# Routing with a flag event of its own, and norms and residuals over two tiles, in a two-stack block kernel

## The diff under test

- Routing: the flag has its own event, which TensorE and ScalarE await in place of "slot"; VectorE makes the pick matrix before the expert ranks; the arms stand in the other order (the gathered arm is the If, the dense one the Else); the mean squares behind the experts stand inside both arms on TensorE; the first group's rows are gathered before the send.
- Norms: a new function at ScalarE squares a projection's output straight from PSUM and multiplies it by gain and gate as it copies it; VectorE's part is left with two operations over two tiles at a time; squares are taken two tiles at a time; the table load ahead of each inverse root is gone.
- First banks of the stages: two output tiles advance together with each input tile, in place of one after the other.
- Output: four transfers, each when its two tiles are ready.

```diff
 def feature_bank(w, m0, ncols, rhs, nk, bank, *events, norm=None):
-    for m in range(m0, min(m0 + 2, tiles)):
-        for k in range(nk):
-            if norm is not None and m == m0:
-                pe.wait_ge(*at("h", norm, k))
-            ins = pe.matmul(..., start=(k == 0), stop=(k == nk - 1))
+    ms, ks = range(m0, min(m0 + 2, tiles)), range(nk)
+    for m, k in [(m, k) for m in ms for k in ks] if norm is None else [(m, k) for k in ks for m in ms]:
+        if norm is None:
+            start = k == 0
+        else:
+            start = k == 0 and m == m0
+            pe.wait_ge(*at("h", norm, k))
+        ins = pe.matmul(..., start=start, stop=(k == nk - 1), skip_group_check=norm is not None)
...
 # gathered_experts, TensorE
+    pe.wait_ge(*at("h_tok", l))
     pe.wait_ge(*at("pick", l))
+    group_rows(0, 0, banks[6])
+    pe.wait_ge(*at("slot", l))
     send(0, banks[5])
-    group_rows(0, 0, banks[6])
     group_rows(0, 1, misc)
...
 # moe, TensorE (ScalarE and VectorE likewise turn their arms)
-    pe.wait_ge(*at("slot", l))
-    pe.wait_ge(*at("h_tok", l))
+    pe.wait_ge(*at("overflow", l))
     flag = pe.value_load(overflow[0:1, 0:1])
+    def arm_ends():
+        pe.sem_inc(PE.sem, n0 + top - PE.n)
+        PE.n = n0 + top
+        PE.mark(("experts", l))
+        mean_square(norm, range(KT), banks[2])
-    with pe.If(flag > 0):
+    with pe.If(flag < 1):
+        gathered_experts(l)
+        pe.wait_ge(*PE.now())
+        arm_ends()
+    with pe.Else():
         dense_experts(l)
         pe.wait_ge(*GATE_UP.now())
         pe.wait_ge(*DOWN.now())
-        pe.sem_inc(PE.sem, n0 + top - PE.n)
-    with pe.Else():
-        gathered_experts(l)
-        pe.wait_ge(*PE.now())
-        pe.sem_inc(PE.sem, n0 + top - PE.n)
-    mean_square(norm, range(KT), banks[2])
+        arm_ends()
...
 # VectorE, routing
-    ts(overflow[:, :], mo.cmb[:, 0, 0:1], 0.0, None, ALU.is_gt, None)
+    ts(overflow[:, :], mo.cmb[:, 0, 0:1], 0.0, None, ALU.is_gt, None, ("overflow", l))
...
     reduce(mo.slot[:, :, :], mo.rank[:, :, :], ALU.add)
+    for b in range(2):
+        ts(mo.pick[:, b, :], col("slot_no", 0, N_SLOTS), mo.slot[:, b, :], None, ALU.is_equal, None, *[("pick", l)] * b)
...
 # VectorE, residuals (the gain times the gate is now made earlier, in gated_gain)
-    for k in range(KT):
-        stt(y[:, k, :], y[:, k, :], col2[:, k:k + 1], rstd, ALU.mult, ALU.mult)
-        tt(x[:, k, :], x[:, k, :], y[:, k, :], ALU.add, ("x", n + 1, k))
+    inv = rstd.unsqueeze(1).broadcast_to([P, 2, T])
+    for g in range(4):
+        tiles = slice(2 * g, 2 * g + 2)
+        tt(y[:, tiles, :], y[:, tiles, :], inv, ALU.mult)
+        tt(x[:, tiles, :], x[:, tiles, :], y[:, tiles, :], ALU.add, ("x", n + 1, 2 * g), ("x", n + 1, 2 * g + 1))
...
 # ScalarE
 def inverse(n, bank):
-    logs()
     sc.wait_ge(*at("ms", n, KT - 1))
...
+def leave(n, y, m, bank, *events):
+    count = bank.shape[1]
+    act(squares[:, m:m + count, :], bank, ACT.Square, *[("sq", n, m + j) for j in range(count)])
+    sc.wait_ge(*at("gain", n))
+    for j in range(count):
+        act(y[:, m + j, :], bank[:, j, :], ACT.Identity, *(events if j == count - 1 else ()),
+            scale=small[:, 8 + m + j:9 + m + j])
...
 # project_out; the FFN's way out likewise, one tile at a time
-        copy(y[:, 2 * g:2 * g + 2, :], pairs(banks[g][:, :]), ("proj_copy", stage, g))
+        leave(n, y, 2 * g, pairs(banks[g][:, :]))
...
 # SyncE
-    sp.wait_ge(*at("finished"))
-    sp.dma_start(out, x.rearrange("p k t -> p (k t)")).then_inc(s_out, 16)
+    for g in range(4):
+        sp.wait_ge(*at("x", 13, 2 * g + 1))
+        sp.dma_start(out[:, 2 * g * T:(2 * g + 2) * T], ...).then_inc(s_out, 16)
```

More of the change, by code:

```diff
@@ L430, in feature_bank @@
                 tiles = -(-ncols // P)
-                for m in range(m0, min(m0 + 2, tiles)):
+                ms, ks = range(m0, min(m0 + 2, tiles)), range(nk)
+                for m, k in [(m, k) for m in ms for k in ks] if norm is None else [(m, k) for k in ks for m in ms]:
                     width = min(P, ncols - m * P)
-                    for k in range(nk):
-                        if norm is not None and m == m0:
-                            pe.wait_ge(*at("h", norm, k))
-                        ins = pe.matmul(bank[0:width, (m - m0) * T:(m - m0 + 1) * T], w[:, k, m * P:m * P + width],
-                                        rhs[:, k, :], start=(k == 0), stop=(k == nk - 1))
+                    if norm is None:
[3 more added lines that the diff above has]
+                        pe.wait_ge(*at("h", norm, k))
+                    ins = pe.matmul(bank[0:width, (m - m0) * T:(m - m0 + 1) * T], w[:, k, m * P:m * P + width], rhs[:, k, :],
+                                    start=start, stop=(k == nk - 1), skip_group_check=norm is not None)
                 ins.then_inc(*PE.tick(*events))
@@ L479, in in_halves @@
             def in_halves(l):
+                first = piece(("in", l, UNITS[0]), KT)
+                pe.wait_ge(*landed("in", l, UNITS[0]))
+                feature_bank(first, 0, 2 * P, h, KT, mix_bank(UNITS[0]), ("in", l, UNITS[0]), ("used", "in", l, UNITS[0]),
+                             norm=NORM_OF["mix", l])
+                yield
                 for n, u in enumerate(UNITS):
+                    if n == 0:
+                        continue
                     tokens = u in ("tok0", "tok1")
@@ L600, in head_mean @@
                               start=True, stop=True).then_inc(*PE.tick(("head_ms", l, n)))
-                project(4)
+                project(3)
                 project()
@@ L961, in moe @@
                 n0, up, down = PE.n, GATE_UP.n, DOWN.n
-                with pe.If(flag > 0):
+                norm = NORM_OF["moe", l] + 1
+                def arm_ends():
[7 more added lines that the diff above has]
+                    arm_ends()
+                ends = PE.n, GATE_UP.n, DOWN.n
+                PE.n, GATE_UP.n, DOWN.n = n0, up, down
+                with pe.Else():
                     dense_experts(l)
@@ L965, in moe @@
                     pe.wait_ge(*DOWN.now())
-                    pe.sem_inc(PE.sem, n0 + top - PE.n)
-                ends = GATE_UP.n, DOWN.n
-                PE.n, GATE_UP.n, DOWN.n = n0, up, down
-                with pe.Else():
-                    gathered_experts(l)
-                    pe.wait_ge(*PE.now())
-                    pe.sem_inc(PE.sem, n0 + top - PE.n)
[L973 to L976, removed]
-                mean_square(norm, range(KT), banks[2])
+                    arm_ends()
+                assert ends == (PE.n, GATE_UP.n, DOWN.n)
                 PE.mark(("end", "p", "moe", l))
@@ L1042, in gla @@
                 w_z = col("gla_w_z", 0, KT * GLA_RANK).rearrange("p (k n) -> p k n", k=KT)
+                first = piece(("gla_in", 0, 1), KT)
+                pe.wait_ge(*landed("gla_in", 0, 1))
                 for k in range(KT):
@@ L1046, in gla @@
                                     stop=(k == KT - 1))
-                ins.then_inc(*PE.tick(("gla_z",)))
+                    if k == KT - 1:
+                        ins.then_inc(*PE.tick(("gla_z",)))
+                    for m in range(2):
+                        last = pe.matmul(banks[0][:, m * T:(m + 1) * T], first[:, k, m * P:(m + 1) * P], h[:, k, :],
+                                         start=(k == 0 and m == 0), stop=(k == KT - 1), skip_group_check=True)
+                last.then_inc(*PE.tick(("gla_in", 0)))
                 pe.wait_ge(*at("gla_z_copy"))
@@ L1057, in in_halves @@
                     for u, i in enumerate(GLA_UNITS):
-                        if u < 0:
+                        if u < 1:
                             continue
@@ L1077, in gla @@
                 beside = in_halves()
-                for _ in range(2 * (4 - 0)):
+                for _ in range(2 * (4 - 1)):
                     next(beside)
@@ L1502, in chunk @@
                         ada(12 * (l + 1) + MOE_ADA.index(p), parts)
-                for b in range(2):
-                    ts(mo.pick[:, b, :], slots, mo.slot[:, b, :], None, ALU.is_equal, None, *[("pick", l)] * b)
                 sent(0, banks[5])
@@ L1620, in moe @@
                 reduce(mo.slot[:, :, :], mo.rank[:, :, :], ALU.add)
+                for b in range(2):
+                    ts(mo.pick[:, b, :], col("slot_no", 0, N_SLOTS), mo.slot[:, b, :], None, ALU.is_equal, None,
+                       *[("pick", l)] * b)
                 for b in range(2):
@@ L1633, in moe @@
                 n0, before_arms = V.n, ADA.n
-                with vec.If(flag > 0):
-                    dense_experts(l)
+                with vec.If(flag < 1):
+                    gathered_experts(l)
                     vec.wait_ge(*V.now())
@@ L1640, in moe @@
                 with vec.Else():
-                    gathered_experts(l)
+                    dense_experts(l)
                     vec.wait_ge(*V.now())
@@ L1651, in moe, with gated_gain, residual @@
```

(53 more changed lines are left out.)

7 lines of the change are left out of this document (2 added, 5 removed).

## The program it belongs to

```python
# first stack, each of 2 layers
h = rmsnorm(x, norm_mix_g[layer]) * (1.0 + sc_mix) + sh_mix
x = x + g_mix * token_mixer(h, ...)
h = rmsnorm(x, norm_ffn_g[layer]) * (1.0 + sc_ffn) + sh_ffn
x = x + g_ffn * hierarchical_moe(h, ...)
x = rmsnorm(x, final_norm_g)
# hierarchical_moe: the best of 4 groups for each token, the best 2 of its 8 experts
hid = silu(t @ w_gate[e]) * (t @ w_up[e]);  y += combine[t, e] * (hid @ w_down[e])
# second stack, each of 2 layers (RG, FFN; GLA, FFN)
h = rmsnorm(x, norm_g[i, 0]) * (1.0 + sc_m) + sh_m
x = x + gt_m * rmsnorm(mixer(h), norm_g[i, 1])
h = rmsnorm(x, norm_g[i, 2]) * (1.0 + sc_f) + sh_f
x = x + gt_f * rmsnorm(conv_ffn(h), norm_g[i, 3])
```

## The kernel as it stood

| what | before |
|---|---|
| time, median of 3 (lowest to highest) | 1816.22 us (1811.48 to 1817.03) |
| the profiled execution's own time / its span | 1814.21 us / 1812.4 us |
| mean granted TensorE clock, share of full speed | 0.964 |
| TensorE busy (matmul) | 1686.4 us, 93% |
| VectorE busy | 783.1 us, 43% |
| ScalarE busy | 428.0 us, 24% |
| output transfer, issue to landing, 1024 KB | 3.9 us |

### Profiler output for the unedited kernel

One profiled execution on the slowest core, in us unless ns is written; L12 is line 12 of the kernel. 1 busy time (PEld: TensorE's weight loads), 2 busy tenths in 40 slices (PEclk: granted clock), 3 DMA queues, 4 the chain that ended last, 5 costly groups with the idle time before them and its releaser, 6 DMA issues. The chain is left out here.

```text
span 1812.4 us, 18993 instructions
## 1 busy us (share of the span) xinstructions
PE 1686.4 (93%) x7420; PEld 1153.6 (64%) x7420; DVE 783.1 (43%) x1542; ACT 428.0 (24%) x680; POOL 20.1 (1%) x23
## 2 busy tenths in 40 slices
PE   4999879999989998899999898899998999899996
PEld 3767733333367677333333587688886768688885
DVE  5866442233137664332331348476642452333302
ACT  3234211111142343111110452322202222322200
POOL 0000000000000000000000000000000000000000
PEclk8999979999999998899999899999999999899998
DMA  9556539999942655499999355477674223243340
GB/s 401 210 219 268 209 138 389 420 421 421 421 178 93 255 232 209 181 396 419 422 421 423 150 209 214 180 303 311 271 302 182 93 93 139 77 155 140 105 150 24
DMA packets 54096, 446.31 MB, mean 246 GB/s; under 512 B 6256, under 2 KB 6256, under 8 KB 6384
## 3 DMA queue, kind: packets, MB, share of 16 engines
q1 hardware_dynamic: 54000, 445.00, 61.5%
HBM read 443.93 MB, written 1.05 MB: 246 GB/s over the span
## 5 line engine op out<-in xcount | busy, mean ns | idle before, releaser
L436 PE MATMUL bank<-normed,weight_ring 128*128 128x256 f32 x1664 | 365.8, 383 | 7.4 <-ACT normed L1816 7.4
L436 PEld LDWEIGHTS bank<-normed,weight_ring 128*128 128x128 f32 x1664 | 318.7, 192 | 54.7 <-DVE normed L1180 8.9
L798 PE MATMUL bank<-weight_ring,arena 128*64 128x512 f32 x1024 | 244.3, 601 | 1.7 <-DVE arena L1188 1.7
L1217 DVE SCALAR_TENSOR_TENSOR weight_ring<-weight_ring,parameter_table 128x1024 f32<-128x1024 f32 x192 | 237.1, 1280 | 17.7 <-DMA weight_ring<-weights 17.7
L1820 ACT ACTIVATE arena<-bank 128x512 f32<-128x512 f32 (+1 forms) x144 | 82.6, 574 | 671.3 <-PE bank L1137 146.8
L1188 DVE COPY arena<-bank 128x512 f32<-128x512 f32 (+3 forms) x136 | 78.9, 580 | 330.7 <-PE bank L721 102.2
L1816 ACT ACTIVATE arena<-bank,parameter_table 128x256 f32<-128x256 f32 (+1 forms) x182 | 101.6, 558 | 421.7 <-PE bank L436 198.2
L1180 DVE SCALAR_TENSOR_TENSOR arena<-bank,parameter_table,arena 128x255 f32<-128x255 f32 (+2 forms) x236 | 113.7, 482 | 181.3 <-ACT arena L1816 174.3
L499 PE MATMUL bank<-normed,weight_ring 128*128 128x256 f32 (+1 forms) x736 | 177.1, 398 | 14.6 <-ACT normed L1816 10.1
L499 PEld LDWEIGHTS bank<-normed,weight_ring 128*128 128x128 f32 (+1 forms) x736 | 140.1, 194 | 45.0 <-DVE normed L1180 10.9
L1137 PE MATMUL bank<-arena,weight_ring 128*128 128x256 f32 x704 | 154.2, 379 | 0.0
(11 more groups left out here) (153 smaller groups left out, 1410.5 us busy)
## 6 DMA issues: line engine op xcount, KB each, us to landing
weight_ring<-weights SPq DMA_DIRECT2D x310, 1024.0 KB, 10.0
weight_ring<-weights SPq DMA_DIRECT2D x43, 2048.0 KB, 9.2
weight_ring<-weights SPq DMA_DIRECT2D x16, 1408.0 KB, 6.4
parameter_table<-table SPq DMA_DIRECT2D x1, 3679.0 KB, 28.7
residual<-x_t SPq DMA_DIRECT2D x1, 1024.0 KB, 14.1
y_t<-residual SPq DMA_DIRECT2D x1, 1024.0 KB, 3.9
parameter_table<-table SPq DMA_DIRECT2D x1, 727.5 KB, 4.2
weight_ring<-weights SPq DMA_DIRECT2D x2, 32.0 KB, 20.4
```

The costliest lines, as they stand in the source:

```text
L436: ins = pe.matmul(bank[0:width, (m - m0) * T:(m - m0 + 1) * T], w[:, k, m * P:m * P + width], rhs[:, k, :], start=(k == 0), stop=(k == nk ...
L798: ins = pe.matmul(bank[64 * j:64 * j + 64, :], mo.gath[:, half, k, rows:rows + 64], wv[:, 2 * kk + j, :], start=(k == 0), stop=(k == KT - 1))
L1217: vec.scalar_tensor_tensor(out=w, in0=w, scalar=col("one"), in1=row, op0=ALU.mult, op1=ALU.mult, accum_out=mods[:, 4 * j + m:4 * j + m + 1 ...
```

## A guess before measuring

The prediction took TensorE as busy 93% of the span, with the change acting where it is not. Its terms summed to 25 us, said as 23 us because some would hide behind other waits: 1793 us, range 1784 to 1803.

## Timing with the edit

The kernel now needs 0.8% less time.

The changed kernel took 1802.33 us (median of four, 1799.19 to 1802.92), the kernel before 1816.01 us beside it: ratio 0.992, 95% interval 0.9896 to 0.9944. By the medians that is 13.7 us less; the ratios on record are estimates of their own and need not equal the quotient of two medians. The profiled execution's span fell from 1812.4 to 1797.3 us.

A forecast was written before the change was run, and what follows sets the result against it.

The forecast's parts named there:

- the norms' work at the ends of the stages: Norms between stages and the run's end: shorter residuals, squares at ScalarE, no table loads, output in quarters; 12.8 us together.
- residuals: At the norms, eight two-tile operations replace sixteen: 1.5 us at each of three inner norms, 2.1 at the last, 6.6 us.
- squares: At four norms, ScalarE squares straight from PSUM, dropping VectorE's 0.69 us: about 2 us.
- table loads: Ahead of inverse roots, removing the 1.28 us load, which covers a 0.7 us mean, gives 0.55 us five times: 2.7 us.
- the output: At the end of the run, sending the output in quarters gives 1.5 us.
- The routing: Entry into the experts: earlier flag, no jump, 3 us less per layer, 6 in all; exit jumps take 2 us off for both.
- the first banks' term: Starts of six stages: two tiles for each arrival fill TensorE's wait for the norm's tiles; 1.4 us each, 8.4 us.
- exits of 14 us each on TensorE: Exits from the experts: jumping the unused arm costs TensorE 14 us each, entries gain nothing, near 1823 us; slower 0.03.

## Review

### Why the prediction was right, and which term of it was not

The forecast was 23 us faster, 1793 us (1784 to 1803); measured were 13.7 us, 1802.3 us. The direction was right, and so was the mechanism at the norms. That the time lies inside the range, by 0.7 us, is partly luck: the interval of the measured ratio (0.9896 to 0.9944 of 1816.0 us, so 1797 to 1806 us) reaches beyond it, and two of the three parts of the sum came out otherwise than they were reasoned.

**The main cause of the measured gain is the norms' work at the ends of the stages**: squares and gain taken by ScalarE straight from PSUM, residuals in two-tile operations, no table load ahead of the inverse root, output in quarters. The forecast gave it 12.8 us (6.6 for residuals, 2.0 for squares, 2.7 for table loads, 1.5 for the output). Put alone into the kernel before, it brought 11.3 us (1817.2 to 1805.9 us, ratio 0.9925, 0.99 to 0.995), and from the RG stage to the end the profiled time fell from 782.5 to 772.2 us. No run parts its four pieces from each other; the traces show some of them. At the last FFN, sixteen VectorE operations over 7.8 us became eight over 5.8 us, 2.0 us where 2.1 us were forecast; the last output transfer lands in about 2 us, not 3.9. At the inner norms the gain hung on TensorE's clock. From the last bank's end to the next first matmul, about 2.6 us less were forecast (1.5 for residuals, 0.5 for squares, 0.55 for the table load). Behind the gated linear attention (GLA) 15.5 us became 13.1 us, 2.4 us less, with sixteen mean-square records in 5.49 us; behind the gated linear recurrence (RG) 15.5 us became 13.9 us, 1.6 us less, since there these records took 6.28 us, at a granted clock of 0.50 for their first 4 us, and ended 2.0 us after the last square. VectorE's shorter work had made TensorE the slowest link.

**The routing came out near its size, by other amounts, which is luck.** The forecast said 6 us less at two entries, 2 us more at two exits. Put alone into the kernel before, it brought 3.3 us (1814.3 to 1811.0 us, ratio 0.9976, 0.9959 to 0.9992). The entries gained twice what was forecast, 12.0 us in the two layers (33.6 to 27.2 and 33.3 to 27.7 us from the routing matmuls to the first gate matmul): in place of the 4.0 us for flag load and jump, TensorE then waited only for the picks. Most of this came with the turn of the arms: with the arms in their old order, and the flag's own event and the early picks kept, the two entries of the changed kernel were 64.7 us together, against 66.9 us before the change and 54.9 us with them turned. The exits gave back part: from the last scatter matmuls to VectorE's first residual operation 3.8 us became 5.2 and 5.9 us in the changed kernel, because VectorE passes the unused arm there; with the arms in their old order it was 3.8 us again. The profiled execution with the old order lost 9.8 us at the entries and got back 3.4 us at the exits, and yet that kernel took 1799.5 us, no more than with the arms turned (1802.3 us). So these runs show where the jump is paid, not that the turn saves time. The rest of the entries' gain was lost in the second mixer, which no line of this part touches: with the routing alone it grew from 183.9 to 189.4 us. Of these 5.5 us, about 1.4 us is a later landing of the last modulation piece, 1.4 us lies in the twenty records right behind it (2.08 and 4.10 us in place of 1.13 and 3.62, at a granted clock of 0.56 to 0.59), and 2.8 us in two groups of sixteen matmul records that ran at half clock for longer (6.40 us in place of 5.31, and 5.38 in place of 3.69). Why the routing brings the late piece about was not traced.

**The step that failed is the first banks' term**: "Two tiles for each arrival fill it: 1.4 us at six stages, 8.4 us". Put alone into the kernel before, the new first banks brought 2.2 us (ratio 0.9985, 0.9971 to 1.0), and taking them out of the changed kernel did not slow it (1798.3 us against 1802.3 us). The forecast had read the 2.2 us that the convolution stage lost at its start as waiting for tiles, and filled it with work at the steady rate. But most of it was TensorE's clock: in that bank the granted clock was 0.89, 0.50 and 0.76 over three windows of 2 us, which makes 1.7 us lost (an estimate from these three figures). In each of four first banks of the kernel before (second mixer, RG, both FFNs) it was down to 0.50 to 0.54 for 2 us, in which TensorE did five to seven records and not eleven. A matmul of two records then takes about 0.8 us (2 us for five), longer than the 0.6 us between arriving tiles (eight shifts in 4.7 us at ScalarE), and there is no waiting left to fill.

The waiting that the forecast had in mind is there only at full clock. Where the clock was 1.00 from the start, RG's first 128 records took 28.99 us with the old order (in two kernels) and 27.86 us with the new one (in three), 1.1 us less; where it began at 0.53 to 0.62, they took 29.62 us with the old and 29.55 us with the new. In the changed kernel two of these four banks had the full clock: RG and the last FFN were 1.8 and 2.0 us shorter than before, at RG 1.1 us by the order and the rest by the clock; the second mixer and the first FFN, at 0.51 to 0.64, gained less than 0.4 us. Whether the order has a part in which bank gets the full clock is open. In GLA, where the first bank was mixed with the product for its gate, the stretch from its first matmul to the end of the first four banks rose from 35.5 to 37.3 us. The first mixer was 2.4 to 4.1 us longer in the profiles of all four kernels with the new bank than in the kernel before; some 1.6 us of it is one group of sixteen records behind a wait of 2.26 us, which took 5.31 to 5.38 us in all four, and 3.69 us in three of the four kernels with the old bank. Why was not settled.

The parts alone add up to 16.8 us (11.3, 3.3 and 2.2), the whole brought 13.7 us. The difference lies within the intervals of these runs. The way in which the time could have ended above 1816 us, exits of 14 us each on TensorE, was far off: the exits cost 1.4 and 2.0 us, and on VectorE.

### What to carry to other kernels

Time lost behind a norm is not all waiting for data: read the granted clock of that stretch before you fill it. Here the new order of the first bank gained 1.1 us at a clock of 1.00 and 0.07 us where it began at 0.53 to 0.62. Where a branch skips a long arm, look at both ends: with the arm that runs put first, the two entries were 9.8 us shorter and the two exits 3.4 us longer, and the kernel's time did not show a gain. Merging short operations on the engine that ends a stage (sixteen over 7.8 us into eight over 5.8 us here) gained most at the last stage, where nothing after it can take the gain back; at an inner norm the next engine in the chain can become the slowest link.

### What was not expected of the hardware

The same code at the same place ran at either clock. The first FFN's 704 records took 154.22 us before, 153.87 us in the changed kernel and 152.18 us in the kernel before with the new first banks alone. The granted clock fell even as a bank's work began: ahead of the first FFN's bank it was 1.00 before and in the changed kernel, inside it 0.50 and 0.51. Sixteen records behind the same 2.26 us wait in the second mixer, before and then after:

```profile
655.16 3.69 PE L499 MATMUL bank<-normed,weight_ring 128*128 128x256 f32 x16 [2.26 <-ACT arena L1816]
```

```profile
654.01 5.29 PE L507 MATMUL bank<-normed,weight_ring 128*128 128x256 f32 x16 [2.26 <-ACT arena L1835]
```

3.69 us in one, 5.29 us in the other. Single executions of the kernel before, on one chip, ranged from 1811.06 to 1823.56 us, so a difference of 4 us between two kernels needs many runs.

The jump past a long arm shows as two stops on TensorE. In the changed kernel with the arms in their old order, it was 4.5 us from the flag to the first expert matmul, and one matmul later there was a second stop of 2.02 us; with the arm that runs put first it was 1.8 us, ended by the picks. The Trainium skill, "Runtime: NRT & Kernel Launch", section on instruction fetch mechanics, says that a taken branch to a target outside the instructions already loaded has to fetch them by DMA before the engine goes on. The trace agrees in kind: both stops are shown as "issue", with nothing else to wait for.

The table load ahead of an inverse root took 1.28 us each time, and in the last norm Ln began directly behind it (1797.99 plus 1.28 is 1799.27; Ln started at 1799.28 us). The Trainium skill, "ScalarE: Activation LUTs", section "What ACT_TABLE_LOAD costs", gives 1.28 us for the load, which the trace confirms, and 1.38 us for a drain at every switch to another set; no drain shows behind this load, which may not have been a switch.
